# A new place for two own tiles' weights, later requests for two loads, a wait moved behind two tiles, and one PSUM bank at the end of a hybrid decoder step

## The chip, the cores and the metric

The kernel runs on all 8 NeuronCores of one Trainium2 chip (two dies of four cores). The time is that of the device in microseconds, taken on the slowest core. Each core has five engines with a queue of instructions each: PE (matmul; its weight loads are shown as PEld), DVE (vector), ACT (scalar, activation functions), POOL and SP. POOL, SP and ACT also issue DMAs; all DMAs of a core share its 16 DMA engines. "Before" was run three times: 596.78, 597.18 and 604.78 us, median 597.18 us.

## What is computed

One inference step of a two-layer decoder, for a prompt of 256 tokens and 8 samples of one new token each (here every core has the whole prompt's columns and one sample: 257 columns). Everything is 32-bit floating point. Per layer:

```
u = RMSNorm(x);  P = u @ W_in            # 43 tiles of 128 output features
A: Mamba-2 SSD    B: mLSTM    C: latent attention (paged cache)    D: attention to 256 memory tokens
each of A..D is gated by SiLU(z) of its own quarter
x = x + concat(A, B, C, D) @ W_out
```

and at the end, for both groups, `y = RMSNorm(x) * final_norm_g`. The outputs are y, the latent and rotary cache entries, the memory keys and values, and the states of A and B.

## The kernel before

**Who computes what.** There is no traffic between cores. Layer 0 is computed for all 257 columns on each core. In the last layer (`LAST`, which is layer 1) a core needs the full width only for what the states and keys need. The rest (gates z, queries, output) it computes for 32 prompt tokens of its own and its sample, 33 rows (`OWN_N`). These tiles are called own tiles. In them the weights are the moving operand (256 columns) and the 33 rows are the stationary one.

**The tiles of the input projection.** Tiles 0 to 22 come first (tile 13 doesn't exist), then 23, 34 to 42, 24 to 33 (`TILE_ORDER`). Two tiles make a chunk of 1 MB, 128 partitions x 2048 numbers; chunk c holds tiles 2c and 2c+1. Chunks come in the order `RING_IN`, whose position is called `at`. Position 17 is chunk 12 (tiles 24, 25), 18 is chunk 13 (26, 27), 21 is chunk 14 (28, 29), and 8, 12, 23 (`SPARE_AT`) are the chunks 8, 17 and 16.

**Where weights live.** The ring has two slots of one chunk, each filled by two DMAs of 512 KB with semaphores of their own (`slot_in`), one per half, that is one per tile. A half is asked for by POOL when PE has finished the tile that used it before (`pj_mm` counts finished tiles). In the last layer the three spare chunks go as a single DMA of 1 MB each to `out_slots[3]`, an unused part of the tile `pt` (`early_in`). The outer weights (`R_MK`, `R_MV`, `R_UQ`) go through `big[0]` and `big[1]` by SP. The small weights `wsm` (1 MB: value up-projection and the latent's key weights) and `wk` (512 KB) are loaded by SP too; both count on `wsm_in`, 16 each. The own tiles' results are accumulated in PSUM bank 7 (`FILL_BANK`), four tiles to a group.

**Order.** Each queue's order is the program's; nothing reorders. What matters around the change:

- POOL's loop over `at` (L606 on) calls `in_chunk`, and places gathers of the paged cache (`kr`, `latT`, 2 each) at fixed positions among the chunks. Every request waits in line for those ahead of it. In the last layer `in_chunk(8)` came behind `in_chunk(1)`.
- SP's loop over layers waits on PE's counters, one after the other: `R_MK` after chunk positions, then in layer 0 `wsm` at L466, then constant tables.
- In the last layer's `attention_own`, PE takes the own tiles one by one between parts of the attention; tile 24 stands behind tile 42, then the scores `own_scores(1)`, then tile 25. Behind the attention follow the products and transposes of the recurrence (L1269 to L1337), then a wait for `tok_act` and `tok_dve` (L1342, L1343), tiles 28 and 29, and `own_masked` (L1308).
- uT holds the normalised input u, 8 x 257 columns. In the last layer it is read by the full-width tiles, the last of which is tile 22; later the sample's memory keys and values and at the end `y_tok` are put into it.
- The end: `out_own` multiplies the 33 rows of the gated mixture with W_out. Output columns 0 to 511 (group 0) go to partitions 0 to 32 of bank 0, columns 512 to 1023 (group 1) to partitions 64 to 96 of bank 1. ScalarE squares and sums each group (L1925), PE adds the two groups' sums (L1503), ScalarE forms the root, DVE multiplies sum, root and gain (L2750) for each group, SP stores each.

## Time and profile before

The profiled execution took 601.68 us on the device. Its span on the slowest core (core 1), from the first to the last instruction, is 599.8 us.

| core 1 | busy us | share | instructions |
|---|---|---|---|
| PE | 569.9 | 95% | 2983 |
| PE weight loads | 435.5 | 73% | 2983 |
| DVE | 244.3 | 41% | 715 |
| ACT | 178.2 | 30% | 411 |
| POOL | 140.2 | 23% | 195 |

The eight cores' spans reach from 583.6 to 599.8 us. The DMA engines moved 100.97 MB, 168 GB/s on average. In the chain of work that ended last PE has 86%, DMA 7%, DVE and ACT 2% each.

How to read it: a row of the order of time has its start, its length, engine, line, operation, what is written <- what is read, and how many instructions were merged. A bracket at its end is the idle time of that engine just before the row, and what ended it. "x16" on PE are 8 matmuls, since each matmul of 32-bit data shows as two instructions. GB/s is what the core's DMA engines moved.

### The profile page before, as it was taken

What the parts mean: (1) busy time and instruction counts of PE and PEld (TensorE: products, weight loads), DVE (VectorE), ACT (ScalarE), POOL (GpSimd) and SP (SyncE); (2) the same over time, 40 slices, a digit from 0 to 9 for tenths busy, and PEclk for the clock granted to TensorE, in tenths of its full rate; (3) what the DMA queues carried; (4) which work ended last, traced back from release to release, by engine and by line L of the source; (5) the groups of instructions that cost most, each with busy time, mean ns of one, the idle gap of its engine ahead of it and who ended that gap; (6) DMA issues with size and microseconds to landing.
All of it is one profiled execution on the core that took longest, in us unless ns stands there. A gap on an engine that the chain in (4) does not pass through costs nothing.

```text
span 599.8 us, 7863 instructions; the slowest of 8 cores (583.6 to 599.8 us)
## 1 busy us (share of the span) xinstructions
PE 569.9 (95%) x2983; PEld 435.5 (73%) x2983; DVE 244.3 (41%) x715; ACT 178.2 (30%) x411; POOL 140.2 (23%) x195
## 2 busy tenths in 40 slices
PE   4999989999999999999999999999899998999996
PEld 3888868758877777786777788888575545787842
DVE  3322566111115745575551222322585335245431
ACT  2121523022216433256560000011630352245521
POOL 0111112002302013225440111111113056135540
PEclk9999999999999999999899999999999999689999
DMA  7886794445415008445322464864867899444773
GB/s 170 243 210 160 186 305 129 159 162 153 140 40 160 1 19 239 130 127 172 98 62 70 123 193 139 286 189 166 233 223 201 310 253 264 165 160 124 236 209 126
DMA packets 30696, 100.97 MB, mean 168 GB/s; under 512 B 5662, under 2 KB 8126, under 8 KB 28098
## 3 DMA queue, kind: packets, MB, share of 16 engines
q0 software_dynamic: 19440, 70.79, 40.7%
q1 hardware_dynamic: 10642, 28.62, 15.0%
q10 hardware_dynamic: 576, 1.05, 0.5%
q8 instruction: 24, 0.39, 0.3%
q14 instruction: 14, 0.11, 0.1%
HBM read 95.34 MB, written 5.11 MB: 167 GB/s over the span
## 4 chain that ended last, share of the span: by engine, by line
PE 86%; DMA 7%; DVE 2%; ACT 2%; issue 1%; POOL 1%; another core or an unknown queue 1%; DVEq 0%; SPq 0%; ACTq 0%
PE ps L740 28%; PE ps L1456 9%; PE ps L836 9%; DMA ring<-in_weights 7%; PE ps L987 5%; PE ps L1011 5%; PE ps L767 3%; PE ps L699 2%; PE ps L775 2%; PE ps L1472 2%; PE ps L1052 2%; PE ps L714 1%; PE ps L824 1%; PE ps L1378 1%; PE ps L1157 1%
## 5 line engine op out<-in xcount | busy, mean ns | idle before, releaser
L740 PE MATMUL ps<-uT,ring 128*128 128x257 f32 x832 | 188.6, 382 | 4.1 <-DMA ring<-in_weights 2.3
L740 PEld LDWEIGHTS ps<-uT,ring 128*128 128x128 f32 x832 | 155.6, 190 | 31.5 <-issue 5.3
L554 POOL DMA_DIRECT2D ring<-in_weights x102 | 55.8, 549 | 366.4 <-PE ps L740 222.6
L836 PE MATMUL ps<-wk,lat 128*128 128x260 f32 (+1 forms) x256 | 61.5, 390 | 2.1 <-ACT QR L1581 2.1
L1456 PE MATMUL ps<-pt,ring 128*128 128x257 f32 x256 | 57.7, 382 | 1.6 <-DMA ring<-in_weights 0.9
L836 PEld LDWEIGHTS ps<-wk,lat 128*128 128x128 f32 x256 | 48.6, 194 | 12.3 <-issue 2.9
L1456 PEld LDWEIGHTS ps<-pt,ring 128*128 128x128 f32 x256 | 47.8, 189 | 9.8 <-DMA ring<-in_weights 1.3
L1540 ACT ACTIVATE scr<-ps,cst 128x514 f32<-128x514 f32 (+5 forms) x16 | 11.7, 734 | 96.8 <-PE ps L748 57.2
L611 POOL DMA_INDIRECT lat<-in_lat,lat_rows x32 | 31.0, 968 | 30.2 <-PE ps L836 22.5
L611 POOL DMA_INDIRECT lat<-in_latT,lat_rows x32 | 32.5, 1017 | 22.5 <-issue 7.3
L1672 ACT ACTIVATE pt<-ps 128x257 f32<-128x257 f32 x18 | 6.9, 383 | 92.4 <-PE ps L740 92.4
L2156 DVE COPY pt<-ps 128x257 f32<-128x257 f32 x15 | 6.4, 425 | 58.4 <-PE ps L740 58.4
L2178 DVE SCALAR_TENSOR_TENSOR xc<-pt,par,xc 128x255 f32<-128x255 f32 (+2 forms) x72 | 28.9, 478 | 0.4
L987 PE MATMUL ps<-lat 128*128 128x256 f32 x128 | 28.3, 381 | 0.0
L1011 PE MATMUL ps<-lat 128*128 128x512 f32 x64 | 27.9, 594 | 0.0
L987 PEld LDWEIGHTS ps<-lat 128*128 128x128 f32 x128 | 24.2, 190 | 4.4 <-issue 1.2
L767 PE MATMUL ps<-xc,ring 128*128 128x257 f32 x64 | 17.2, 429 | 8.8 <-DMA ring<-in_weights 8.6
L1011 PEld LDWEIGHTS ps<-lat 128*128 128x128 f32 x64 | 12.1, 190 | 14.8 <-issue 14.8
L767 PEld LDWEIGHTS ps<-xc,ring 128*128 128x128 f32 x64 | 13.6, 216 | 11.7 <-DMA ring<-in_weights 8.8
L699 PE MATMUL ps<-ring,u_own 128*33 128x256 f32 x128 | 18.4, 421 | 3.7 <-DMA ring<-in_weights 2.4
L2170 DVE COPY pt<-ps 128x257 f32<-128x257 f32 x12 | 5.1, 426 | 35.9 <-PE ps L740 35.9
L2312 DVE SCALAR_TENSOR_TENSOR lat<-ps,par,scr 128x1024 f32<-128x1024 f32 x2 | 2.6, 1284 | 37.4 <-ACT scr L1542 37.4
(505 smaller groups left out, 766.7 us busy)
## 6 DMA issues: line engine op xcount, KB each, us to landing
ring<-in_weights POOLq DMA_DIRECT2D x101, 512.0 KB
lat<-in_weights SPq DMA_DIRECT2D x8, 1024.0 KB, 5.0
pt<-in_weights POOLq DMA_DIRECT2D x7, 1024.0 KB, 8.8
lat<-in_memT SPq DMA_DIRECT2D x2, 1024.0 KB, 9.7
wsm<-in_wsm SPq DMA_DIRECT2D x2, 1024.0 KB, 13.6
lat<-in_weights SPq DMA_DIRECT2D x3, 576.0 KB, 6.6
wk<-in_wsm SPq DMA_DIRECT2D x2, 512.0 KB, 7.3
states<-gatescr SPq DMA_DIRECT2D x1, 1024.0 KB, 7.5
```

What stands on the lines that cost most here:

```text
L554: pool.dma_start(ring[:, at % 2, a * 1024:a * 1024 + wide], weights[:, a * 1024:a * 1024 + wide]).then_inc(slot_in[at % 2][a].sem, 16)
L611: pool.indirect_dma_start(out=to, out_offset=None, in_=d[table], in_offset=bass.IndirectOffsetOnAxis(ap=rows_, axis=0)).then_inc(done.sem, 16)
L699: last = mm(ps[g * GROUP:g * GROUP + OWN_N, FILL_BANK, 0:OWN_W], uo[:, at, :], w[:, k, g, :], start=at == 0, stop=at == KT - 1)
L740: last = mm(ps[:, bank, 0:T], w[:, k, :], u3[:, k, :], start=k == 0, stop=k == KT - 1)
L767: last = mm(ps[:, 2 + a, 0:T], w[:, a, k, :], xg[:, k, :], start=k == 0, stop=k == KT - 1)
L775: last = mm(ps[:, bank + i, 0:width], ones[0:n, :], t, start=j == 0, stop=j == len(group) - 1)
L836: last = mm(ps[:, 2 * (j % KEY_SETS) + half, 0:260 - first], latT[:, j, c * P:(c + 1) * P], wk[:, 2 * c + half, first:260], start=c == 0, ...
L987: last = mm(ps[:, 4 + c, h * MEM:(h + 1) * MEM], w[:, h, k, :], memn[:, k, :], start=k == 0, stop=k == KT - 1)
L1011: last = mm(ps[:, 2 + m, :], memn[:, 4 * c + k, m * P:(m + 1) * P], w[:, k, :], start=c == 0 and k == 0, stop=c == 1 and k == 3)
L1052: last = mm(ps[:, bank + h, 0:T], w, x, start=i == 0, stop=i == len(parts) - 1)
L1456: last = mm(ps[:, c, 0:T], w[:, k, :], pt[:, Z + k, :], start=i == 0, stop=i == MIX_TILES - 1)
L2178: stt(xc[:, c, s:SEQ], pt[:, c, 0:SEQ - s], col(C_CW + j * CT + c), xc[:, c, s:SEQ], ALU.mult, ALU.add)
```

## The change

1. **A home for chunk 12.** `U_AT = 17` joins the positions of the last layer that don't use the ring. POOL waits for tile 22 and loads the whole chunk by one DMA of 1 MB into `uT[:, 0:SLOT]`, with the semaphore `chunk_in_u_home`. Tiles 24 and 25 both wait for that and read from uT. As position 17 leaves slot 1 of the ring, chunk 14 waits for tiles 40 and 41 in place of 24 and 25. `load_memory`, which writes into uT, now waits for tile 25.
2. **Chunk 8** of the last layer is asked for after chunk 4, not after chunk 1.
3. **`wsm` of layer 0** is asked for after both `R_UQ` loads, not at tile 17. The wait ahead of `product(6)` in layer 0 now asks for `wk` alone.
4. **The wait** for `tok_act` and `tok_dve` in the last layer stands behind tiles 28 and 29.
5. **One bank at the end.** Both output groups accumulate in bank 0, on their own partitions. ScalarE squares partitions 0 to 96 in one operation, DVE copies the two groups' sums to the column that PE reads, DVE multiplies with the gain ahead of the root and with the root behind it, each one operation of 97 rows, and group 0 is stored by ACT's queue, group 1 by SP's. `fin_g` is cleared at the start, so that the unused rows hold numbers.

```diff
 def loads_of(at, a, l=0):
-    skipped = (AT_QK, AT_V, *SPARE_AT) if l == LAST else ()
+    skipped = (AT_QK, AT_V, U_AT, *SPARE_AT) if l == LAST else ()
...
-                if l < LAST:
-                    sp.dma_start(wsm[:, :, :].rearrange("p a n -> p (a n)"), small[:, 1024:3072]).then_inc(wsm_in.sem, 16)
...
                     load_big(l, R_UQ, c, 1152)
+                if l < LAST:
+                    sp.wait_ge(*wsm_in(l, 16))
+                    sp.dma_start(wsm[:, :, :].rearrange("p a n -> p (a n)"), small[:, 1024:3072]).then_inc(wsm_in.sem, 16)
...
                     load_states(l)
+                    sp.wait_ge(*pj_mm(l, TILE_ORDER.index(25) + 1))
                     load_memory(l)
...
+                    if at == U_AT:
+                        pool.wait_ge(*pj_mm(l, TILE_ORDER.index(22) + 1))
+                        pool.dma_start(uT[:, 0:SLOT], d["weights"][CHUNKS * l + n]).then_inc(u_home_in.sem, 16)
-                    if at in (AT_QK, AT_V, *SPARE_AT):
+                    if at in (AT_QK, AT_V, U_AT, *SPARE_AT):
                         return
-                    if before in (AT_QK, AT_V, *SPARE_AT):
+                    while before in (AT_QK, AT_V, U_AT, *SPARE_AT):
                         before -= 2
...
-                for at in (0, 1, 8, *range(2, 8), 9, 10, 11) if l == LAST else range(1, 12):
+                for at in (0, 1, 2, 3, 4, 8, 5, 6, 7, 9, 10, 11) if l == LAST else range(1, 12):
...
+                elif l == LAST and at == U_AT:
+                    pe.wait_ge(u_home_in.sem, 16)
+                    return uT[:, 0:SLOT]
...
-                    pe.wait_ge(*wsm_in(l, 32))
+                    pe.wait_ge(*wsm_in(l, 16))
                     product(6)
...
+                if l == LAST:
+                    for m in range(28, 30):
+                        later(l, m)
                 pe.wait_ge(*tok_dve(l, 2))
                 pe.wait_ge(*tok_act(l, 3))
...
-                    for m in range(28, 30):
-                        later(l, m)
                     own_masked()
...
-                            last = mm(ps[g * GROUP:g * GROUP + OWN_N, g, :], own_z[:, MIX_ORDER[i], :],
+                            last = mm(ps[g * GROUP:g * GROUP + OWN_N, 0, :], own_z[:, MIX_ORDER[i], :],
...
-            for g in range(2):
-                r = slice(g * GROUP, g * GROUP + OWN_N)
-                fn(y_tok[r, :], ps[r, g, :], ACT.Square, scale=D_MODEL ** -0.5, accum_out=fsum[r, 0:1]).then_inc(f_sq.sem, 1)
+            r = slice(0, GROUP + OWN_N)
+            fn(scr[r, 0:512], ps[r, 0, :], ACT.Square, scale=D_MODEL ** -0.5, accum_out=fsum[r, 2:3]).then_inc(f_sq.sem, 1)
             act.wait_ge(f_sum.sem, 1)
             root(fsum[:, 1:2], ps[:, 2, 0:1]).then_inc(f_rs.sem, 1)
+            act.wait_ge(f_out.sem, 1)
+            act.dma_start(d["o_y"][0], y_tok[0:OWN_N, :]).then_inc(y_saved.sem, 16)
...
+            dve.wait_ge(f_sq.sem, 1)
+            for r in (slice(0, OWN_N), slice(GROUP, GROUP + OWN_N)):
+                last = copy(fsum[r, 0:1], fsum[r, 2:3])
+            last.then_inc(f_own.sem, 1)
+            r = slice(0, GROUP + OWN_N)
+            tt(y_tok[r, :], ps[r, 0, :], fin_g[r, :], ALU.mult)
+            dve.drain()
             dve.wait_ge(f_rs.sem, 1)
-            for g in range(2):
-                r = slice(g * GROUP, g * GROUP + OWN_N)
-                stt(y_tok[r, :], ps[r, g, :], fsum[r, 1:2], fin_g[r, :], ALU.mult, ALU.mult).then_inc(f_out.sem, 1)
+            ts(y_tok[r, :], y_tok[r, :], fsum[r, 1:2], None, ALU.mult).then_inc(f_out.sem, 1)
```

What stands in POOL's queue in the last layer, from the ring half for tile 42 to the gathers behind chunk 13, before (`pt` 128x2048 is the spare chunk 16, the next two are `load_ml`; the four ring rows behind `kr` are chunk 12's two halves and chunk 13's):

```order
L554 DMA ring<-in_weights 128x1024
L566 DMA pt<-in_weights 128x2048
L619 DMA pt<-in_weights 128x1024
L619 DMA pt<-in_weights 128x512
L611 DMA kr<-in_krope,kr_rows 128x128 x2
L554 DMA ring<-in_weights 128x1024 x4
L611 DMA lat<-in_latT,lat_rows 128x256 x2
```

and in the changed kernel:

```order
L558 DMA ring<-in_weights 128x1024
L570 DMA pt<-in_weights 128x2048
L626 DMA pt<-in_weights 128x1024
L626 DMA pt<-in_weights 128x512
L618 DMA kr<-in_krope,kr_rows 128x128 x2
L573 DMA uT<-in_weights 128x2048
L558 DMA ring<-in_weights 128x1024 x2
L618 DMA lat<-in_latT,lat_rows 128x256 x2
```

Chunk 12 keeps its place behind the two `kr` gathers, as one request in place of two.

PE in the last layer at the end of the recurrence's transposes, with what each first instruction waits for, before (L699 are own tiles, here 28 and 29, L1308 is `own_masked`):

```order
L1333 MATMUL ps<-cst,xc 128x128 [waits tok_dve,sample_dve_steps]
L1337 MATMUL ps<-pt 128x1 x4
L699 MATMUL ps<-ring,u_own 33x256 [waits slot1_low_in,tok_act,tok_dve]
L699 MATMUL ps<-ring,u_own 33x256 [waits slot1_high_in]
L1308 MATMUL ps<-QR,xc 128x32 [waits own_recurrence_in]
```

and in the changed kernel:

```order
L1343 MATMUL ps<-cst,xc 128x128 [waits tok_dve,sample_dve_steps]
L1347 MATMUL ps<-pt 128x1 x4
L709 MATMUL ps<-ring,u_own 33x256 [waits slot1_low_in]
L709 MATMUL ps<-ring,u_own 33x256 [waits slot1_high_in]
L1318 MATMUL ps<-QR,xc 128x32 [waits own_recurrence_in,tok_act,tok_dve]
```

The order of work is the same; the waits for `tok_act` and `tok_dve` went from tile 28 to `own_masked`.

SP in layer 0 from the second `R_MK` load to the first rows of the gates, before (`lat` 128x2048 are `R_MK` and `R_MV`, 128x1152 are `R_UQ`):

```order
L424 DMA lat<-in_weights 128x2048
L466 DMA wsm<-in_wsm 128x2048
L440 DMA cst<-in_cst 128x768
L442 DMA cst<-in_cst 64x592 x2
L424 DMA lat<-in_weights 128x2048 x2
L486 DMA o_lat<-pt 128x514
L424 DMA lat<-in_weights 128x1152 x2
L499 DMA states<-gatescr 128x2048
```

and in the changed kernel:

```order
L426 DMA lat<-in_weights 128x2048
L442 DMA cst<-in_cst 128x768
L444 DMA cst<-in_cst 64x592 x2
L426 DMA lat<-in_weights 128x2048 x2
L487 DMA o_lat<-pt 128x514
L426 DMA lat<-in_weights 128x1152 x2
L494 DMA wsm<-in_wsm 128x2048
L503 DMA states<-gatescr 128x2048
```

`wsm` went from behind the second `R_MK` load to behind the two `R_UQ` loads.

## Rows read from the trace of the kernel before

**Rows 1.** The page: its first line and PE's busy time.

```profile
span 599.8 us, 7863 instructions; the slowest of 8 cores (583.6 to 599.8 us)
PE 569.9 (95%) x2983; PEld 435.5 (73%) x2983; DVE 244.3 (41%) x715; ACT 178.2 (30%) x411; POOL 140.2 (23%) x195
```

**Rows 2.** The list of cores: span and mean granted clock of PE.

```profile
core 1: 599.8 us, clock 0.984
core 2: 595.1 us, clock 0.990
...
core 5: 584.7 us, clock 0.997
```

**Rows 3.** Order of time, PE, core 1, layer 0, tiles 20 and 21.

```profile
81.25 3.75 PE L740 MATMUL ps<-uT,ring 128*128 128x257 f32 x16 [1.38 <-DMA ring<-in_weights]
85.93 3.75 PE L740 MATMUL ps<-uT,ring 128*128 128x257 f32 x16 [0.93 <-DMA ring<-in_weights]
```

**Rows 4.** Order of time, DMA requests at 73 us, core 1.

```profile
72.94 0.34 SPq L466 DMA_DIRECT2D wsm<-in_wsm  x1
73.21 0.53 POOL L554 DMA_DIRECT2D ring<-in_weights  x1 [2.95 <-PE ps L740]
```

**Rows 5.** Order of time, core 1: SP's two R_UQ loads, first matmuls with wsm.

```profile
120.78 7.20 SPq L424 DMA_DIRECT2D lat<-in_weights  x2
...
171.05 1.45 PE L1090 MATMUL ps<-wsm,pt 128*128 128x512 f32 x3
```

**Rows 6.** The page's DMA issues: KB each, median us to landing.

```profile
wsm<-in_wsm SPq DMA_DIRECT2D x2, 1024.0 KB, 13.6
```

**Rows 7.** Order of time, PE, core 2, layer 1, first tiles.

```profile
387.10 17.67 PE L740 MATMUL ps<-uT,ring 128*128 128x257 f32 x80 [1.84 <-DMA ring<-in_weights]
```

**Rows 8.** Order of time, PE, core 1, layer 1, tile 15 and chunk 8's first tile.

```profile
423.66 1.05 PE L714 MATMUL ps<-ring,u_own 128*33 128x384 f32 x5 [1.54 <-DMA ring<-in_weights]
...
425.93 3.75 PE L740 MATMUL ps<-uT,pt 128*128 128x257 f32 x16
```

**Rows 9.** Order of time, POOL, core 1: the two halves of chunk 12.

```profile
487.40 0.60 POOL L554 DMA_DIRECT2D ring<-in_weights  x1
492.53 0.57 POOL L554 DMA_DIRECT2D ring<-in_weights  x1 [4.53 <-PE ps L699]
```

**Rows 10.** Order of time, PE, core 1: tile 24 and tile 25.

```profile
496.52 1.06 PE L699 MATMUL ps<-ring,u_own 128*33 128x256 f32 x8 [2.35 <-DMA ring<-in_weights]
...
498.54 1.06 PE L699 MATMUL ps<-ring,u_own 128*33 128x256 f32 x8
```

**Rows 11.** Stretches, core 1: stretch, length, busy by engine, PE clock, DMA share, GB/s.

```profile
492.00:496.00 4.00, 2.17 (x20) 1.01 (x17) 2.72 (x13) 3.97 (x3) 1.83 (x4) 1.00 0.95 257
496.00:500.00 4.00, 3.48 (x40) 1.40 (x40) 1.84 (x9) 1.10 (x1) 2.46 (x4) 1.00 0.98 298
515.00:520.00 5.00, 5.00 (x28) 3.58 (x23) 0.00 (x0) 0.96 (x3) 0.00 (x0) 0.54 0.22 82
520.00:525.00 5.00, 5.00 (x24) 3.67 (x25) 1.70 (x5) 0.31 (x1) 0.00 (x0) 0.50 0.00 0
```

**Rows 12.** Order of time, PE, core 1: tiles 28 and 29.

```profile
514.40 2.72 PE L699 MATMUL ps<-ring,u_own 128*33 128x256 f32 x16 [1.31 <-DVE pt L2599]
```

**Rows 13.** Order of time, PE, core 5: tiles 28 and 29.

```profile
505.75 1.92 PE L699 MATMUL ps<-ring,u_own 128*33 128x256 f32 x16 [0.16 <-DVE pt L2599]
```

**Rows 14.** Order of time, core 1: the end, from the Square to the scaled output.

```profile
593.53 0.59 ACT L1925 ACTIVATE uT<-ps 33x512 f32<-33x512 f32 x1 [14.04 <-PE ps L1472]
...
594.24 0.59 ACT L1925 ACTIVATE uT<-ps 33x512 f32<-33x512 f32 x1
...
595.10 0.38 PE L1503 MATMUL ps<-final_sums,same_token 128*128 128x1 f32 x2 [1.61 <-ACT uT L1925]
...
596.15 1.53 DVE L2750 SCALAR_TENSOR_TENSOR uT<-ps,final_sums,final_gain 33x512 f32<-33x512 f32 x2 [6.88 <-ACT final_sums L1542]
```

**Rows 15.** Order of time, DVE, core 1, start.

```profile
7.72 0.62 DVE L2107 TENSOR_SCALAR xc<-xT,par 128x257 f32<-128x257 f32 x2 [5.01 <-DMA xT<-in_xT]
```

More of the change, by code:

```diff
@@ L225, in build @@
         same = sb("same_token", [P, P])
-        fsum = sb("final_sums", [P, 2])
+        fsum = sb("final_sums", [P, 3])
         qs = sb("query_scales", [P, 4])
@@ L386, in build @@
         saved, kv_saved = sig("saved", 16 * 5), sig("memory_saved", 32)
-        f_out, y_saved = sig("fin_norm"), sig("y_saved")
+        f_own = sig("final_sums_of_own")
+        f_out, y_saved, fin_clear = sig("fin_norm"), sig("y_saved"), sig("final_gain_cleared")
         own_in, own_ready, own_turn = sig("own_first_in"), sig("own_ready"), sig("own_turned")
@@ L393, in build @@
         early_in = sig("early_chunks_in")
[L394 removed]
+        ml_in, uq_in, u_home_in = sig("ml_weights_in"), sig("query_weights_in"), sig("chunk_in_u_home")
         s_turn = sig("own_context_turned", 2)
@@ L470, in _ @@
                         sp.dma_start(to, weights[:, at:at + to.shape[1]]).then_inc(uq_in.sem, 16)
+                    sp.wait_ge(fin_clear.sem, 1)
                     for g in range(2):
@@ L540, in _ @@
                 sp.sem_inc(layer_free.sem, 1)
-            for g in range(2):
-                sp.wait_ge(f_out.sem, g + 1)
-                sp.dma_start(d["o_y"][g], y_tok[g * GROUP:g * GROUP + OWN_N, :]).then_inc(y_saved.sem, 16)
+            sp.wait_ge(f_out.sem, 1)
+            sp.dma_start(d["o_y"][1], y_tok[GROUP:GROUP + OWN_N, :]).then_inc(y_saved.sem, 16)
             sp.wait_ge(y_saved.sem, 32)
@@ L573, in in_chunk @@
                         free = (o_mm if a else o_half)(l, at - 1)
-                    elif before in (AT_QK, AT_V):
+                    elif l < LAST and before in (AT_QK, AT_V):
                         free = (pj_mm(l, TILE_ORDER.index(2 * RING_IN[at - 4] + 1) + 1) if a else
@@ L1501, in _ @@
                     out_own(MIX_EARLY, MIX_TILES)
-                    pe.wait_ge(f_sq.sem, 2)
+                    pe.wait_ge(f_own.sem, 1)
                     mm(ps[:, 2, 0:1], same[:, :], fsum[:, 0:1], start=True, stop=True).then_inc(f_sum.sem, 1)
@@ L2101, in _ @@
             nc.vector.memset(fsum[:, :], 0.0)
+            nc.vector.memset(fin_g[:, :], 0.0).then_inc(fin_clear.sem, 1)
             nc.vector.memset(qs[:, :], 1.0)
@@ L2746, in _ @@
             dve.wait_ge(fin_in.sem, 32)
+            dve.wait_ge(f_sq.sem, 1)
[5 more added lines that the diff above has]
+            dve.drain()
             dve.wait_ge(f_rs.sem, 1)
-            for g in range(2):
-                r = slice(g * GROUP, g * GROUP + OWN_N)
-                stt(y_tok[r, :], ps[r, g, :], fsum[r, 1:2], fin_g[r, :], ALU.mult, ALU.mult).then_inc(f_out.sem, 1)
+            ts(y_tok[r, :], y_tok[r, :], fsum[r, 1:2], None, ALU.mult).then_inc(f_out.sem, 1)
 INS = dict(
```

4 lines of the change are left out of this document (2 added, 2 removed).

## The prediction

> **What bounds the kernel now.** I read the page's first part, then the list of cores, then the order of time on PE, then the queues around each of PE's waits. The slowest core's span is 599.8 us and its PE is busy 569.9 us of it [rows 1]. So what can be won quickly is the idle time of PE plus the tail behind its last matmul. The cores run the same program and don't wait for one another; the kernel ends with the slowest. The list shows 599.8 us at a mean granted clock of 0.984, then 595.1 at 0.990, while the quickest takes 584.7 at 0.997 [rows 2]. I work the sum on core 1, because it sets the end, and use cores 2 and 5 to see which waits are common.
>
> **Small weights asked for later (layer 0).** In the first layer PE waits 1.38 us and 0.93 us for a half of a ring slot, at tiles 20 and 21 [rows 3]. The second of those halves was issued at 73.21 and its tile began at 85.93, 12.7 us later; the 1 MB of `wsm` went out at 72.94, in the same half microsecond [rows 4]. That is one megabyte of competition beside two half megabytes that PE is about to need. After the change it is issued behind both `R_UQ` loads, which were issued from 120.78 on. The two take 7.20 us to go out, so `wsm` follows at about 128; its first reader, L1090, starts at 171.05 [rows 5]. Some 43 us of PE work hide a load whose median is 13.6 us [rows 6]. The wait of `product(6)` falls to 16, which is right, since it reads `wk`. Still ahead of the ring halves is the 1 MB of `R_MK`, and 0.7 MB of tables now starts 0.4 us sooner, so I don't give back all of 2.31 us: I take 2.0, with 0 and 2.3 as bounds (0 if `R_MK` alone makes the halves late).
>
> **Early chunk asked for later (layer 1).** Chunk 8 goes from behind chunk 1 to behind chunk 4. Core 2 waits 1.84 us for a ring half at 387.10, early in the layer [rows 7]; core 1 has no such wait there, but one of 1.54 us at 423.66 [rows 8]. The first is what the edit can remove. The second belongs to chunk 7's second half: its slot becomes free only when tile 11 is done and tile 13 does not exist, so the time to fetch it is short with or without chunk 8. On core 1 I count 0, bounds -0.5 (chunk 8 now shares the engines with chunks 4 to 6) and +1.5. It is asked for when tile 5 is done, and tiles 6 to 15 hide it until its first use at 425.93 [rows 8].
>
> **A home in u for chunk 12 (tiles 24 and 25).** This is the part I expect to cost time. The order of POOL shows that the new DMA stands where the first half of chunk 12 stood: behind the spare 1 MB, the two `load_ml` issues and two gathers. POOL came there at 487.40 with no idle time before it, so the slot was not what the first half waited for. The second half did wait for PE, 4.53 us, until 492.53 [rows 9]. PE wanted tile 24 about 494.2 and got it at 496.52, a wait of 2.35 us [rows 10]. The engines of the DMA were 0.95 and 0.98 busy at 257 and 298 GB/s from 492 to 500 [rows 11]: the first half was late for the bytes queued ahead of it, and none of those bytes leaves. What changes is that one DMA of 1.05 MB raises one semaphore, so tile 24 must now wait for both halves. At 257 GB/s the first 0.52 MB takes 2.0 us, so chunk 12 begins to move near 494.5; the whole takes 1.05 MB / 298 = 3.5 to 1.05 / 257 = 4.1 us and lands at 498.0 to 498.6. Tile 24 then starts 1.5 to 2.1 us later. Tile 25 was issued 2.0 us after tile 24 without a wait [rows 10], so all of it reaches the path on this core; I take +1.8 us. Bounds: -0.5 (larger rows move so much faster that the whole chunk comes when its half did, and on cores that also waited for tile 25 that wait goes) and +2.5. Chunks 13 and 14 are asked for earlier, but PE shows no wait for them, so that is worth nothing here. `load_memory` now also waits for tile 25, which is over at 499.6, before the states that SP waits for anyhow.
>
> The Trainium skill ("DMA: Bandwidth & Descriptors", Anatomy of one DMA) fits a software-queue DMA as 2.0 us plus bytes over 436 GB/s: 4.4 us for the whole and 3.2 us for each half. Taken one after the other the two halves would cost 6.4 us, so that rule makes the merged load 2.0 us cheaper and would turn this term from +1.8 into about -0.2. The trace disagrees as far as it goes: tile 25 followed tile 24 by 2.0 us with no wait, so the second half did not pay a fixed cost of its own.
>
> **The wait behind two own tiles.** Tiles 28 and 29 needed `tok_act` and `tok_dve` before; now only `own_masked` behind them does. Core 1 waited 1.31 us there, for L2599 on DVE, core 5 only 0.16 us [rows 12, 13]. The two tiles take 1.92 us at full clock on core 5 [rows 13], more than the wait, and their weights are in by then. So the whole wait is covered: -1.3 us on core 1 (bounds -1.3 and -0.1). If chunk 14 were late, the wait would simply turn into one for the ring.
>
> **The end.** Now ScalarE squares the two groups one after the other (593.53, 594.24), PE's sum starts at 595.10, and DVE scales both in 1.53 us from 596.15 [rows 14]. After: one Square of 97 rows, about as long as one of the two since columns set its time, so 0.7 us less; two small DVE copies and one more handover give back some 0.35 us; and one closing DVE operation over 512 columns in place of two, 0.75 us less. The product with the gain (about 0.75 us) runs while PE and ScalarE form the root, roughly 1.05 us; were it longer, it would add its excess. Output groups now share a bank but not rows, and PE issued them one after the other already. Together -1.1 us, bounds -0.3 and -1.6. The added memset of `fin_g` falls into the 5.01 us in which DVE waits for `xT` [rows 15], so 0.
>
> **Sum.** -2.0 + 0 + 1.8 - 1.3 - 1.1 = -2.6 us on core 1; its own execution took 601.68 us (span 599.8), giving 599.1. That execution lies 4.5 us above the median of the runs, 597.18, of which core 1's slow clock near 515 to 525 is a part. Taken off the median: **594.6 us**, own range 592 to 597.
>
> **The rivals.**
> *Late home and a lower clock (slower).* Core 1's clock stood at 0.54 and 0.50 of full speed, that is at 1.2 GHz, for the 10 us after 515 [rows 11], behind the stretch with the waits of 2.35 and 1.31 us; up to 0.46 x 5 + 0.5 x 5 = 4.8 us of matmul time. If PE's wait at tile 24 grows to some 4.2 us, the clock may fall there too; 5 us at half speed cost at most 2.5 us. The edit then costs 1.8 + 2.5 to 4.8, against 4.4 won: 597.1 to 599.4; about 598.5. It decides from the point where the larger wait plus clock exceeds 4.4 us. Against it: the wait of 2.35 us itself was not followed by the low clock at once on core 1.
> The Trainium skill ("TensorE: Matmul & The Clock Gate", What's actually happening) says the low clock is the default and activity lifts it; by that rule this rival is the one to fear.
>
> *The home is free and the clock recovers (faster).* The whole chunk lands with its half and the shorter waits keep 2.4 GHz: -4.4 - 2.4 (half of 4.8), about 590.4. For it: core 5 runs through with 0.997 [rows 2]. Against: the 0.95 to 0.98 busy DMA engines [rows 11]. The rule of the Trainium skill's page "DMA: Bandwidth & Descriptors" cited above leads here; the 2.0 us between tiles 24 and 25 speak against it.
>
> *The waits only move.* `R_MK` still delays tiles 20 and 21, the home costs 1.8, and only the end and tiles 28, 29 gain 2.4: about 596.6, no change that could be seen.
>
> **Chances.** Forecast 0.46; free home with recovered clock 0.22; late home with lower clock 0.19; the waits only move 0.13. About 2% (12 us) is what a measurement of this kernel can tell from no change. Every case lies within that; only with the whole 4.8 us of clock and every wait gone on the slowest core at once does it pass -2%, or with several cores losing clock +2%: 0.04 and 0.03. The range reaches into both rivals: 588.5 to 599.8.
>
> **What the profile after would show.** Step one: tiles 20 and 21 without a wait, L1090 without one for `wsm`. Step two: no wait for the ring below tile 8 on any core, one at tile 15 unchanged. Step three: the wait at tile 24 at 3.5 to 4.5 us, now from `uT`, none at tile 25. Step four: tiles 28 and 29 straight behind the four small matmuls that L1337 is now, and `own_masked` without a wait. Step five: the sum for the norm about 1.2 us behind the last product instead of 1.6. I am wrong if the wait at tile 24 is not longer than 2.4 us, or if a new wait stands at chunk 5 or 6, or before L1090.

## The result, and the profile after

The changed kernel's median is 595.31 us (22 runs, 592.83 to 603.36), that of the kernel before beside it 598.12 us. The ratio is 0.9955, with a 95% interval of 0.9935 to 0.9976: 2.8 us less, under the 2% that count as faster. 594.6 had been forecast, 2.6 less than 597.18.

In the profiled execution of the changed kernel (603.36 us; span 601.6) cores 4, 5 and 7 ran more slowly than the others, and on all three chips of the experiments the cores of one die or of both had a lower granted clock than here; so I read the changed kernel on cores 0 to 3, compare within one group of runs only, and give the slowest core of the quicker die beside the time of the whole program.

| core | span before | span after | clock before | clock after |
|---|---|---|---|---|
| 0 | 587.3 | 583.3 | 0.994 | 0.996 |
| 1 | 599.8 | 591.5 | 0.984 | 0.993 |
| 2 | 595.1 | 592.4 | 0.990 | 0.992 |
| 3 | 588.2 | 587.9 | 0.992 | 0.993 |

The forecast was a sum on core 1. On that core the span fell by 8.3 us, three times the forecast; in the mean of cores 0 to 3 it fell by 3.8.

The page of the changed kernel, its first line, PE's busy time and the DMA issue that answers to [rows 6]:

```profile
span 601.6 us, 7864 instructions; the slowest of 8 cores (583.3 to 601.6 us)
...
PE 570.5 (95%) x2983; PEld 432.7 (72%) x2983; DVE 244.7 (41%) x718; ACT 178.0 (30%) x409; POOL 141.4 (24%) x194
...
wsm<-in_wsm SPq DMA_DIRECT2D x2, 1024.0 KB, 12.6
```

**Layer 0** (answers to [rows 3] and [rows 5]). Order of time, PE, core 1, the stretch with tiles 20 and 21 and the first matmuls with `wsm`:

```profile
63.43 24.82 PE L750 MATMUL ps<-uT,ring 128*128 128x257 f32 x112
...
169.75 3.60 PE L1100 MATMUL ps<-wsm,pt 128*128 128x512 f32 x8
```

On core 1 one row of 112 instructions runs through without a bracket, where 1.38 and 0.93 us stood. Core 2 still waits there, and longer than before (1.18):

```profile
82.53 7.23 PE L750 MATMUL ps<-uT,ring 128*128 128x257 f32 x32 [2.05 <-DMA ring<-in_weights]
```

Added over the eight cores, PE's waits for tiles 20 and 21 were 8.24 us before and are 3.83 now (cores 2, 3 and 5: 2.05, 1.35, 0.43).

**Layer 1, first projection** (answers to [rows 7] and [rows 8]). Order of time, PE, core 1:

```profile
405.01 10.78 PE L750 MATMUL ps<-uT,ring 128*128 128x257 f32 x48 [0.22 <-DMA ring<-in_weights]
...
419.08 1.05 PE L724 MATMUL ps<-ring,u_own 128*33 128x384 f32 x5 [1.57 <-DMA ring<-in_weights]
...
431.19 1.05 PE L724 MATMUL ps<-ring,u_own 128*33 128x256 f32 x6 [0.56 <-DMA ring<-in_weights]
```

Tile 15's wait is what it was (1.54, now 1.57). The early wait of core 2 is gone, and small waits stand at 405, which is tile 10 and so chunk 5, and at 431, where there were none. All ring waits of this stretch, over eight cores, went from 4.6 to 7.4 us; on cores 0 to 3 they stayed at 4.3 and 4.2.

**The home** (answers to [rows 9], [rows 10] and [rows 11]). Order of time, core 1: POOL's request, then PE at tiles 24 and 25:

```profile
483.59 0.59 POOL L573 DMA_DIRECT2D uT<-in_weights  x1
```

```profile
494.55 1.87 PE L709 MATMUL ps<-uT,u_own 128*33 128x256 f32 x8 [4.20 <-DMA uT<-in_weights]
496.35 1.10 PE L1178 MATMUL ps<-pt 128*32 128x256 f32 x8
497.21 1.05 PE L1179 MATMUL ps<-QR,pt 128*32 128x256 f32 x8
498.18 1.06 PE L709 MATMUL ps<-uT,u_own 128*33 128x256 f32 x8
```

The wait is 4.20 us where 2.35 stood, and the same eight matmuls take 1.87 us where they took 1.06. On core 7 it is 8.20 us; a wait of that kind isn't the home's alone, as e_end_only below, which has none, shows 7.36 us there. Stretches of core 1, in the columns of [rows 11]:

```profile
488.00:492.00 4.00, 2.35 (x21) 1.01 (x17) 2.58 (x12) 3.97 (x2) 1.09 (x2) 1.00 0.97 336
492.00:496.00 4.00, 1.45 (x8) 0.54 (x8) 1.24 (x6) 1.28 (x1) 3.44 (x5) 0.83 0.78 222
496.00:500.00 4.00, 4.00 (x37) 1.46 (x35) 1.54 (x4) 0.60 (x2) 1.68 (x2) 0.74 1.02 405
500.00:505.00 5.00, 4.38 (x44) 2.41 (x44) 2.68 (x12) 0.38 (x1) 0.77 (x2) 1.00 0.31 109
```

PE waits, and then its clock stands at 0.83 and 0.74 in the mean of two stretches: for part of them it is at 1.2 GHz. Before, it was 1.00 in both stretches around tile 24 [rows 11], and 0.54 and 0.50 at 515 to 525, behind the wait ahead of tiles 28 and 29. On core 1 those ten microseconds are at full clock now:

```profile
515.00:520.00 5.00, 5.00 (x46) 3.56 (x47) 2.63 (x8) 0.31 (x1) 1.25 (x3) 1.00 0.10 28
520.00:525.00 5.00, 5.00 (x80) 4.57 (x76) 2.46 (x6) 2.04 (x3) 1.58 (x3) 1.00 0.88 286
525.00:530.00 5.00, 5.00 (x32) 4.96 (x31) 3.72 (x10) 2.83 (x5) 1.33 (x2) 0.66 0.41 155
```

Of the later stretches of core 1 only 525 to 530 has a low mean, 0.66. Other cores differ: on cores 4 and 5 of the changed kernel, which waited 4.07 and 3.19 us for VectorE a little earlier, tiles 28 and 29 themselves ran in part at the low clock. Order of time, PE, core 5:

```profile
512.56 0.63 PE L1343 MATMUL ps<-cst,xc 128*128 128x128 f32 x4 [3.19 <-DVE lat L2602]
513.02 0.98 PE L1347 MATMUL ps<-pt 128*128 128x1 f32 x8
513.93 3.53 PE L709 MATMUL ps<-ring,u_own 128*33 128x256 f32 x16
```

**Tiles 28 and 29** (answers to [rows 12] and [rows 13]), core 1, order of time, PE:

```profile
511.16 0.95 PE L1347 MATMUL ps<-pt 128*128 128x1 f32 x8
512.04 1.92 PE L709 MATMUL ps<-ring,u_own 128*33 128x256 f32 x16
513.89 0.63 PE L1318 MATMUL ps<-QR,xc 128*128 128x32 f32 x4
```

No wait stands ahead of the tiles, nor ahead of `own_masked` (L1318).

**The end** (answers to [rows 14]), core 1, order of time by engine:

```profile
586.35 0.60 ACT L1935 ACTIVATE scr<-ps 97x512 f32<-97x512 f32 x1 [14.05 <-PE ps L1483]
...
587.13 0.31 DVE L2762 COPY final_sums<-final_sums 33x1 f32<-33x1 f32 x2 [5.05 <-ACT scr L1935]
587.48 0.69 DVE L2765 TENSOR_TENSOR uT<-ps,final_gain 97x512 f32<-97x512 f32 x1
588.48 0.49 DVE L2768 TENSOR_SCALAR uT<-uT,final_sums 97x512 f32<-97x512 f32 x1 [0.32 <-ACT final_sums L1553]
```

```profile
587.50 0.38 PE L1514 MATMUL ps<-final_sums,same_token 128*128 128x1 f32 x2 [1.20 <-DVE final_sums L2762]
```

From the first Square to the end of the span it was 599.8 - 593.53 = 6.27 us, and is 591.5 - 586.35 = 5.15: 1.1 us less. (From the end of PE's last product to the end of the span it is 6.2 to 6.4 us on all 32 cores profiled with the old end, and 5.0 to 5.3 on all 80 with the new.) PE's wait for the sum fell from 1.61 to 1.20.

**Where the time went.** Three landmarks on PE, which every kernel here has and no edit moves, cut the region of the last three edits in two: the matmuls of L775 that wait 0.46 us for `scr` (now L785), those of L1187 behind tile 25 (now L1197), and PE's sum at the end (L1503, now L1514). I call the first stretch **S** and the second **T**; a length is the difference of two starts in the order of time of PE. Stretches between the landmarks of core 1, before:

```profile
480.60:501.90 21.30, 18.22 (x139) 9.56 (x141) 9.67 (x36) 10.87 (x13) 12.34 (x17) 1.00 0.94 274
501.90:595.10 93.20, 89.80 (x618) 63.40 (x618) 36.82 (x123) 32.38 (x101) 35.79 (x43) 0.93 0.59 182
```

and after:

```profile
476.80:501.30 24.50, 19.68 (x139) 9.82 (x143) 9.81 (x36) 10.86 (x13) 12.78 (x17) 0.93 0.85 280
501.30:587.50 86.20, 84.84 (x617) 60.28 (x618) 37.23 (x126) 32.50 (x99) 34.82 (x42) 0.98 0.59 185
```

S grew by 3.2 us: 1.85 of wait and 1.46 of PE's own work at the lower clock. T shrank by 7.0: 5.0 us of PE's work at the higher clock (0.93 to 0.98) and 2.0 of waits. Over cores 0 to 3 S went from 21.1 to 24.4 us and T from 90.0 to 85.8; up to the first landmark 2.2 us were saved and behind PE's sum 0.7, in all 3.8 of mean span (2.2 - 3.3 + 4.2 + 0.7). Of what core 1 gained ahead of the first landmark (3.8 us) part isn't the edits': the execution of before had a wait that none of them touches, gone in the execution after:

```profile
285.78 1.22 PE L836 MATMUL ps<-wk,lat 128*128 128x256 f32 x4 [2.12 <-ACT QR L1581]
```

### The profile page after: what moved, and what is told of

Read it like the earlier page. It is cut to its first block, busy times and chain, and to the rows that moved or that the text cites. A ratio compares the mean times of both kernels' runs of the same rounds, so it can differ in the third digit from the quotient of the medians.

```text
span 601.6 us, 7864 instructions; the slowest of 8 cores (583.3 to 601.6 us)
## 1 busy us (share of the span) xinstructions
PE 570.5 (95%) x2983; PEld 432.7 (72%) x2983; DVE 244.7 (41%) x718; ACT 178.0 (30%) x409; POOL 141.4 (24%) x194
## 4 chain that ended last, share of the span: by engine, by line
PE 80%; DMA 11%; DVE 2%; another core or an unknown queue 2%; issue 2%; POOL 1%; ACT 1%; SPq 0%; DVEq 0%; ACTq 0%; POOLq 0%
PE ps L750 26%; PE ps L846 9%; PE ps L1467 9%; DMA ring<-in_weights 5%; PE ps L997 5%; PE ps L1021 4%; PE ps L709 3%; PE ps L785 2%; PE ps L1062 2%; DMA uT<-in_weights 2%; DMA pt<-in_weights 2%; PE ps L777 2%; DMA xT<-in_xT 1%; PE ps L1483 1%
## 5 line engine op out<-in xcount | busy, mean ns | idle before, releaser
L1997 DVE TENSOR_REDUCE ssq<-btok 128x4 f32<-128x512 f32 x16 | 10.9, 684 | 17.5 <-ACT btok L1592 16.5
```

## The experiments

Twelve runs on three chips. The table has one row per kernel; "whole" is the median time of the whole program, "late" counts microseconds of PE's waits for tiles 24 and 25, the mean of eight cores; S and T are means of eight cores of the one profiled execution. "Quicker die" is the median over the executions of the slowest core of that die, which is cores 0 to 3 in group 1 and cores 4 to 7 in groups 2 and 3.

| group, kernel | runs | whole | quicker die | late | S | T |
|---|---|---|---|---|---|---|
| (first profiles) before | | | | 2.2 | 21.2 | 88.5 (90.0 on cores 0 to 3) |
| (first profiles) changed | | | | 4.6 | 25.2 | 85.8 on cores 0 to 3 |
| 1, before | 11 | 626.5 | 602.6 | | | |
| 1, e_home_only | 6 | 629.7 | 604.9 | 4.3 | 25.0 | 89.0 |
| 1, e_home_halves | 6 | 623.8 | 601.1 | 2.6 | 22.4 | 86.4 |
| 1, e_no_home | 8 | 621.4 | 600.8 | 2.2 | 21.2 | 87.1 |
| 1, e_home_early | 8 | 619.5 | 601.7 | 0 | 19.3 | 88.2 |
| 2, before | 11 | 630.8 | 604.5 | | | |
| 2, e_home_behind_chunk18 | 6 | 626.0 | 600.2 | 0 | 20.0 on 6 cores | |
| 2, e_home_18_chunk8_back | 8 | 626.7 | 600.9 | 0 | 19.3 | 88.1 |
| 2, e_no_home_again | 8 | 624.4 | 603.0 | 2.1 | 21.4 | 87.6 |
| 2, e_end_only | 8 | 626.8 | 604.0 | 3.4 | 22.6 | 87.8 |
| 3, before | 23 | 623.6 | 617.7 | | | |
| 3, e_changed_again | 12 | 623.4 | 613.4 | 3.9 | 24.8 | 86.4 |
| 3, e_home_18_again | 7 | 620.4 | 610.5 | 0 | 19.3 | 89.7 |
| 3, e_wait_only | 5 | 622.7 | 613.1 | 2.6 | 22.1 | 87.7 |
| 3, e_wsm_only | 10 | 624.0 | 617.4 | 1.6 | 20.7 | 90.3 |

Kernels that leave chunk 12 where it was have an S of 20.7 to 22.6 us, so a difference below about 2 us in S or T between two rows says little; the three profiles with the whole home behind one semaphore have 24.8 to 25.2.

**The home alone.** The kernel before, with `U_AT = 17` and what belongs to it:

```diff
+U_AT = 17
+                    if at == U_AT:
+                        pool.wait_ge(*pj_mm(l, TILE_ORDER.index(22) + 1))
+                        pool.dma_start(uT[:, 0:SLOT], d["weights"][CHUNKS * l + n]).then_inc(u_home_in.sem, 16)
```

> The kernel before with the home in uT alone (one DMA of 1 MB, and the memory's load behind tile 25). My theory: the wait at tile 24 is 3.3 to 4.7 us in place of 0.6 to 2.4 us, the one at tile 25 goes; the time is 1 to 2 us above the kernel before, ratio about 1.002 to 1.003. Rival (the home pays): at or below 1.000.

Measured: 629.66 us beside 626.51, and 2.3 us more on the slowest core of the quicker die. The wait at tile 24 is 3.18 to 5.50 us on every core, as in the changed kernel. Order of time, PE, core 0:

```profile
502.61 1.92 PE L708 MATMUL ps<-uT,u_own 128*33 128x256 f32 x8 [3.18 <-DMA uT<-in_weights]
504.46 1.10 PE L1177 MATMUL ps<-pt 128*32 128x256 f32 x8
505.32 1.10 PE L1178 MATMUL ps<-QR,pt 128*32 128x256 f32 x8
506.35 1.90 PE L708 MATMUL ps<-uT,u_own 128*33 128x256 f32 x8
```

Both tiles take 1.9 us where 1.06 is the length at full clock. So the home costs 25.0 - 21.2 = 3.8 us in S (e_no_home, on this chip, has 21.2 as well), of which the wait is 2.1; the rest is the clock behind it.

**All but the home.** `U_AT = 99`, and `load_memory` without its wait for tile 25.

> The changed kernel with chunk 12 back in the ring, in two halves with a semaphore each; the later loads, the moved wait and the one bank stay. My theory (the home costs time, since tile 24 then waits for the whole megabyte): PE's wait at tile 24 falls from the 3.3 to 4.7 us of the changed kernel's cores to 1 to 2.4 us, a small wait of 0 to 1 us comes back at tile 25, and the time is 1.5 to 2 us below the changed kernel, so a ratio of about 0.992 to the kernel before. Rival (the home pays, by the freed ring slot or by one DMA in place of two): the wait at tile 24 stays above 3 us, or waits appear at tiles 26 to 29, and the time is 1 to 2 us above the changed kernel, ratio about 0.998.

> The same kernel as e_no_home, on this chip and beside the moved home. My theory: the wait at tile 24 is 1 to 2.4 us, and the time lies 1.5 to 2 us below the changed kernel's, ratio 0.992; the kernels with the early home lie 1.5 to 2 us below it. Rival: no difference between the three beyond 0.5 us.

Measured: 621.42 beside 626.51, and 624.40 beside 630.76; 1.8 and 1.5 us less on the slowest core of the quicker die, each within the scatter of these executions by itself. S is back at 21.2 and 21.4, the wait at tiles 24 and 25 at 2.2 and 2.1. Without the home the rest of the change is a gain in the whole program on both chips, and the home's cost in S shows from the other side. The changed kernel didn't run on these two chips.

**One semaphore or two.** The home as two loads of 512 KB, a semaphore each:

```diff
-                        pool.dma_start(uT[:, 0:SLOT], d["weights"][CHUNKS * l + n]).then_inc(u_home_in.sem, 16)
+                        for a in range(2):
+                            part = slice(a * 1024, (a + 1) * 1024)
+                            pool.dma_start(uT[:, part], d["weights"][CHUNKS * l + n][:, part]).then_inc(u_home_in[a].sem, 16)
```

> The changed kernel with the load into uT made as two DMAs of 512 KB with a semaphore each, requested back to back at the same place. If the one semaphore for both tiles is the cost: the wait at tile 24 falls to about that of the kernel before (1 to 2.4 us) and tile 25 waits 0 to 1 us; the time is about 1.5 us below the changed kernel. If one DMA of 1 MB is better than two of 512 KB by a fixed cost each: the wait at tile 24 falls by less than 1 us and tile 25 waits over 1.5 us; no gain.

Measured: 623.77 us beside 626.51, 601.1 beside 602.6 on the quicker die. The wait at tile 24 is 2.6 us in the mean of eight cores (1.89 to 3.68) beside 4.3 in e_home_only, and none stands at tile 25. S is 22.4 in place of 25.0. So most of what the home costs is that tile 24 waits for a half that only tile 25 reads. The Trainium skill ("DMA: Bandwidth & Descriptors", Anatomy of one DMA) gives each software-queue DMA a fixed 2.0 us, by which the two halves should have been the slower way; the 1.7 us that they save at tile 24, with no wait at tile 25 behind it, show that in this full queue they are not.

**Asked for earlier.** The home's request right behind chunk 17's spare slot, where POOL has waited for PE:

```diff
                         in_chunk(l, SPARE_AT[1])
                         in_chunk(l, SPARE_AT[1] + 2)
+                        in_chunk(l, U_AT)
```

> The changed kernel with one request moved: POOL asks for chunk 12 into uT right behind the requests at position 12 (spare chunk 17 and chunk 19), about 35 us ahead of its use, and no longer behind the spare chunk 16, the two load_ml requests and the kr gathers. uT has been free since tile 22. My theory (the wait at tile 24 is made by the bytes queued ahead of chunk 12, not by its home): the wait at tile 24 goes, 3.5 to 4.5 us on every core, with none in its place at tiles 25 to 29, and the time is 3 to 4 us below the changed kernel, ratio about 0.990 to the kernel before. Rival (the DMA engines are simply full from 440 to 510 us): the wait moves to tile 26 or to an earlier ring half and the gain is under 1 us, ratio 0.995.

Measured: 619.46 us beside 626.51; no wait at tile 24, S 19.2 to 19.4 us on every core. POOL asks for the home 30 us ahead of the first landmark (core 0), where it was 7 us behind it in the changed kernel. But 0.42 to 1.54 us of wait stand on seven cores for a ring half ahead of the first landmark: chunk 18 is now behind a megabyte. Order of time, PE, core 0 (the row for tile 36), and further down tile 24 without a bracket:

```profile
485.68 1.06 PE L710 MATMUL ps<-ring,u_own 128*33 128x256 f32 x8 [0.51 <-DMA ring<-in_weights]
...
504.95 1.03 PE L710 MATMUL ps<-uT,u_own 128*33 128x256 f32 x8
```

On the quicker die it gained 0.9 us over before, no more than the kernel without a home; the whole program is 7.1 us quicker than before and 2.0 quicker than without a home. The two measures don't agree on the worth of an earlier request, though its effect on the wait is plain.

**Asked for behind chunk 18.**

```diff
                         in_chunk(l, at)
+                    if l == LAST and at == 13:
+                        in_chunk(l, U_AT)
```

> The changed kernel with the request for chunk 12 into uT behind chunk 18's two halves (position 13), where POOL then has nothing to do for nearly 20 us. In the run with the home's request at position 12 the wait at tile 24 went, but 0.4 to 1.5 us of it came back at tile 36, whose chunk 18 stood behind the home. If the bytes queued ahead make each of these waits: no wait at tile 24 and none at tile 36, time 4 us below the changed kernel, ratio to the kernel before about 0.989. If the DMA engines are the limit from 450 to 500 us whatever the order: 1 to 2 us of waits stay at tiles 36 to 42, and the ratio is about 0.992.

Measured: 626.01 beside 630.76; 600.2 beside 604.5 on the quicker die. The ring waits from chunk 18 to tile 25 are gone on all cores. (S is 19.2 to 19.6 us on five of the six cores whose landmarks the trace has, and 23.0 on core 1, which waited 4.42 us for ScalarE ahead of the second landmark. The mean clock of its cores was 0.912 to 0.936, the lowest of these profiles, and its T is left out.)

The same with chunk 8 asked for as early as before:

> The run e_home_behind_chunk18 with chunk 8 of the last layer asked for behind chunk 1 again, as in the kernel before. If the later request for chunk 8 gains (my term: 0 on most cores, up to 1.8 us on one that waits at tile 4): waits of up to 2 us come back at tiles 2 to 4 on some cores and the time is 0 to 1.5 us above. If it costs (waits of 0.2 to 0.9 us at tile 10 and 0.5 to 0.6 us at tiles 19 and 20 that the changed kernel shows): those go and the time is 0.5 to 1 us below.

Measured: 626.67 us, 600.9 on the quicker die: the difference to its neighbour is below what six and eight runs can tell. The ring waits of layer 1's first projection are 3.4 us over eight cores with chunk 8 early and 6.2 with chunk 8 late; but the same kernel as the latter has 3.2 in group 3, so one pair shows little. All profiles together do: the six kernels with chunk 8 early have 0.2 to 4.6 us (mean 1.9), the eight with chunk 8 late 1.9 to 14.9 (mean 5.7), some 0.5 us a core. The later request wins nothing that can be seen and adds a little wait.

Both again, with the changed kernel beside them:

> The changed kernel itself, on the same chip as the other runs of this group, as the measure for e_home_18_again. Theory (the home's load is queued behind the spare chunk and the layer's tables, so PE waits longer for tile 24): 1.5 to 4 us below the kernel before in time; the wait at tile 24 between 3.5 and 5 us on most cores, 30 to 40 us summed over eight; no wait at tiles 25, 28 and 29. Rival (the home itself costs nothing and the long wait of the first profile belonged to that execution): the wait at tile 24 summed over eight cores stays below 22 us, as in the kernel before.

> The changed kernel with the home's request moved behind chunk 18's, ahead of the spare chunk and the tables. Theory (place in the queue decides): no wait at tiles 24, 25 or at chunk 18's tiles above 0.3 us, ring waits of the last layer's first projection summed over eight cores below 4 us; 2 to 4 us quicker than the changed kernel beside it, 4 to 7 us quicker than the kernel before. Rival (the wait at tile 24 is not on the path to the end, because work behind it waits for other engines): the wait goes, and the time stays within 1 us of the changed kernel beside it.

Measured: the changed kernel 623.41 beside 623.6, ratio 0.9975 (0.9941 to 1.001): on this chip the gain of the first one isn't seen in the whole program, while the slowest of cores 4 to 7 gained 4.3 us. Its wait at tile 24 is 3.06 to 4.99 us, 31.6 over eight cores. With the home behind chunk 18 it is 620.35 us, 3.1 less than the changed kernel and 3.3 less than before; no wait at tiles 24 and 25, and ring waits of 3.2 us over eight cores in the first projection. Stretches S and T of core 1, changed kernel:

```profile
504.70:529.90 25.20, 20.57 (x135) 9.95 (x136) 9.81 (x36) 10.87 (x13) 12.77 (x17) 0.86 0.87 271
529.90:617.80 87.90, 85.05 (x618) 59.50 (x618) 37.33 (x126) 32.40 (x99) 34.81 (x42) 0.98 0.60 181
```

and with the home behind chunk 18:

```profile
497.30:516.70 19.40, 18.08 (x139) 9.64 (x142) 9.93 (x36) 10.86 (x13) 10.71 (x15) 1.00 0.77 230
516.70:608.30 91.60, 89.31 (x618) 62.15 (x618) 37.34 (x126) 32.52 (x99) 35.96 (x44) 0.93 0.62 189
```

S falls by 5.8 us on this core, and T grows by 3.7, since PE's own work in it is 4.3 us longer at the lower clock (0.98 to 0.93). In the mean of the cores it is -5.5 and +3.3. What the wait gives back is thus partly lost again in T. The same shows over all kernels with the moved wait: the 29 cores whose own work in S was lengthened by the low clock have 85.0 us of work in T on average, the 43 whose S was at full clock 86.1 (e_home_behind_chunk18 left out). About 0.6 of the 3.3 us is another thing, a spell at a clock of 0.81 on cores 0 to 3, longer with the home behind chunk 18 (see the last section). It is a tendency and no rule, for core 1 of the changed kernel has the low clock in both (0.83 and 0.74 at 492 to 500, 0.66 at 525 to 530). Why the clock falls to 1.2 GHz in T when no long wait precedes it, these runs don't show.

**The wait behind two own tiles, alone.** The fourth part of the change on the kernel before.

> The kernel before with one edit alone: PE runs the own tiles 28 and 29 ahead of its waits for VectorE and ScalarE instead of behind them. Theory: the wait ahead of tiles 28 and 29 (1.1 to 1.3 us on four cores, 0.16 on the others) is gone on all cores and nothing takes its place; the time falls by 0.1 to 1.3 us, nearer 1 where a core of the first four is the slowest. Rival (chunk 14 is not there that early): tile 28 waits for the ring by about 1 us in its place and the time stays as it was. Waits at tiles 24 and 25 as before, 16 to 23 us summed over eight cores.

Measured: 622.71 beside 623.6 in five runs, too few to tell; on the slowest of cores 4 to 7, the cores that have the wait on this chip, 613.1 beside 617.7, on cores 0 to 3 620.9 beside 621.3. No wait ahead of tiles 28 and 29 on any core, none in its place. Its neighbour e_wsm_only still has it, 0.16 us on cores 0 to 3 and 1.11, 1.38, 1.04, 1.27 on cores 4 to 7, and shows what hangs on it. Order of time, PE, core 5 of e_wsm_only, and its stretches:

```profile
524.37 2.76 PE L708 MATMUL ps<-ring,u_own 128*33 128x256 f32 x16 [1.38 <-DVE pt L2608]
```

```profile
520.00:525.00 5.00, 3.62 (x35) 3.29 (x34) 2.51 (x3) 2.06 (x3) 1.37 (x2) 1.00 1.00 379
525.00:530.00 5.00, 5.00 (x26) 3.58 (x23) 0.00 (x0) 0.93 (x3) 0.00 (x0) 0.53 0.34 116
530.00:535.00 5.00, 5.00 (x24) 3.68 (x25) 1.69 (x5) 0.31 (x1) 0.00 (x0) 0.50 0.00 0
```

That is the pattern of core 1 before ([rows 11] and [rows 12]) on another chip and core: a wait of 1.3 us, then ten microseconds at 1.2 GHz. T is 87.7 us in e_wait_only and 90.3 in e_wsm_only, of which 0.7 are the wait (5.4 over eight cores); but S is 1.4 us longer in e_wait_only (22.1 and 20.7), and e_end_only, which keeps the wait, has a T of 87.8, so this pair doesn't give the price. A count over cores does better. From tile 28's start to L1390 (L1401 in the changed kernel) PE takes 16.9 us at full clock. In the four kernels that keep the wait, the 16 cores that wait 1.0 to 1.4 us took 18.5 to 23.4, 19.6 on average, and the 16 that wait 0.16 us 16.9 to 20.1, 18.3 on average. The 72 cores with the moved wait took 18.3 as well (16.9 to 21.8). So the wait is worth itself, 1.0 us more than on the other cores, and some 1.3 us of low clock behind it: about twice the wait. Ten microseconds of low clock stand on 2 of the 16, and shorter low stretches also where nothing waits.

**The small weights alone.** The third part of the change on the kernel before.

> The kernel before with one edit alone: layer 0's megabyte of small weights is asked for behind both loads of the up-query weights. Theory (it competes with two ring halves): layer 0's waits at tiles 20 and 21, 8.2 us summed over eight cores in the profile of the kernel before, fall to under 4, so by 0.5 us or more for a core in the mean, and by up to 2.3 on the core that waits longest; the time falls by 0 to 2 us; no wait at the small weights' first product. Rival (the memory-key megabyte alone makes the halves late): those waits stay at 6 us or more in sum and the time is unchanged.

Measured: ratio 1.0021 (0.9984 to 1.0057). No wait at tiles 20 and 21 on any core; but e_wait_only beside it, with the small weights where they were, has none either. On this chip there was nothing to win, so the run doesn't settle the cause of the first chip's waits.

**The end alone.** The fifth part on the kernel before.

> The kernel before with the end alone changed (one bank, one Square, product ahead of the root, two queues for the store). My term: the norm's sum starts 1.2 us behind the last product in place of 1.6, and from the last product to the end of the span 1.1 us less on every core; ratio 0.998. If the two copies and the drain eat it: under 0.3 us. If the shared bank slows the output's products: those 32 matmuls take more than 0.22 us each.

Measured: 626.83 beside 630.76, 604.0 beside 604.5 on the slowest core of the quicker die (1.3 us less in the mean of its four spans). From the end of the last product to the end of the span it is 5.0 to 5.2 us on every core, in place of 6.2 to 6.4 in the kernels with the old end: the term of 1.1 us. PE's wait for the sum is 1.20 us on every core, as in the changed kernel.

## Why the prediction was right, and where it was wrong

The total came out at -2.8 us beside a forecast of -2.6, and inside the range of 588.5 to 599.8. But two of its terms were too small in size, with opposite signs, and that the sum held so closely is luck: on core 1, for which it was worked out, the span fell by 8.3 us (2.1 of it a wait that no edit touches), and on a third chip the two kernels can't be told apart (0.9975, 0.9941 to 1.001).

- **Small weights, -2.0.** On core 1 both waits are gone (-2.31), so the term held where it was worked out. Core 2's wait grew from 1.18 to 2.05 and core 3's from 0.36 to 1.35, and over eight cores 4.4 of 8.2 us went, 0.55 a core. `R_MK`, the lower bound's reason, is still ahead of those halves; alone, on a chip that had no such wait, the edit brought nothing. L1100 has no wait, as forecast.
- **Early chunk, 0.** Tile 15's wait unchanged, core 2's early one gone: as said. The forecast of no ring wait elsewhere missed: 0.2 to 0.9 us at 405 and at 431, and over all profiles the late request goes with some 0.5 us more of such waits a core. The bounds were from 0.5 of loss to 1.5 of gain, and it is a loss of about 0.5. The prediction named a new wait at chunk 5 or 6 as a sign of being wrong, and it came: 0.16 to 0.90 us at tile 10 on cores 1, 2 and 5.
- **The home, +1.8: this step was mis-sized.** The wait at tile 24 was forecast at 3.5 to 4.5 and measured at 3.3 to 4.2 on cores 0 to 3 (4.2 on core 1; 4.1 to 4.7 on cores 4 to 6, 8.2 on core 7), none at tile 25, and the cause, one semaphore for both halves behind a queue of earlier bytes, is shown by the two halves (2.6 in place of 4.3) and by the earlier request (0). What the sum left out stood among the rivals: the clock fell behind the longer wait, on all eight cores. From tile 24's start to L1197 it is 5.15 us at full clock (cores 3 to 7 before, less tile 25's wait) and was 6.5 to 7.8. The step measures +3.2 on core 1, +4.0 in the mean of eight (S, 21.2 to 25.2), 2.4 of it wait. The trace of before had a sign of it. The prediction held against this rival that core 1's wait of 2.35 us wasn't followed by the low clock at once; core 2's of 2.25 us was:

```profile
494.52 1.92 PE L699 MATMUL ps<-ring,u_own 128*33 128x256 f32 x8 [2.25 <-DMA ring<-in_weights]
496.38 1.10 PE L1168 MATMUL ps<-pt 128*32 128x256 f32 x8
```

- **The rule on merging.** The Trainium skill's fit ("DMA: Bandwidth & Descriptors", Anatomy of one DMA) would have made this term -0.2, an estimate from its figures. The runs say the opposite.
- **Wait behind two own tiles, -1.3: this step was mis-sized too.** The wait went as forecast. But the ten microseconds at half clock behind it went as well: on core 1 T shrank by 7.0 us, where 1.3 and the 0.4 of the end that lies in T had been counted. The prediction had put that clock into a rival, as half of 4.8 us. Over the 32 cores of the kernels that keep the wait, a core with the long wait had 1.3 us more of low clock behind it than one without; what core 1 gained beyond that isn't shown to be the edit's.
- **The end, -1.1.** 1.1 us on core 1, from 6.27 to 5.15, and the sum waits 1.20 us as forecast. The parts: one Square of 0.60 us in place of two, the two small copies (0.31 together) behind it, the gain's product (0.69) hidden by the root, and 0.49 us behind the root in place of 1.53.
- **The rivals.** The late home with a lower clock at tile 24 came true, though not the slower kernel that it was to make; of the other rival the recovered clock did, on core 1 behind tile 29, but not the free home. The Trainium skill ("TensorE: Matmul & The Clock Gate", What's actually happening) has the low clock as the default and activity as what lifts it, and core 1 agrees twice: PE idled, and then its rows ran at half speed. It had been used against the change only, and it works for it as well. The low stretches of T with no long wait ahead of them aren't explained by these two.

Not settled: how much of the 2.2 us ahead of the first landmark is the edits' (0.2 a core of layer 0's waits on cores 0 to 3; core 2's early wait of 1.84 us is made up for by new ones, 4.3 and 4.2 us of ring waits on these four cores in all; the rest has no row), whether the small weights' term holds on any other chip, and the clock in T.

## What to carry to other kernels

Before two loads are merged into one, ask who waits for the first half: here one semaphore over a megabyte made the first reader wait for bytes that only the second needs, and splitting them took that back. A load into a place that is free anyhow should be asked for where its queue is idle, and behind what is needed sooner: moved behind chunk 18 no wait for it was left, ahead of chunk 18 it delayed chunk 18. And a wait of PE is priced with the clock behind it: 2 us more of wait cost 4 in S, though cores that had the low clock there had about 1 us less of it in T; and 1.0 us more of wait ahead of tile 28 went with 1.3 us more of low clock behind it.
